# Tap products of a depthwise convolution on GpSimd, with its sums, layer norm and one load moved in the schedule

### What does this kernel compute?

```python
def conformer_conv_group(u_a, conv_dw_w, conv_dw_b, conv_ln_g, conv_ln_b):
    val = u_a[..., :CONV_CH]
    gate = u_a[..., CONV_CH:]
    a = val * jax.nn.sigmoid(gate)
    a = depthwise_conv_seq(a, conv_dw_w, conv_dw_b)     # 31 taps
    a = layernorm(a, conv_ln_g, conv_ln_b)
    return jax.nn.silu(a)

def reference(...):
    h = rmsnorm(x, norm1_g)
    u = h @ w_in
    a_out = conformer_conv_group(u[..., :2 * CONV_CH], ...)
    b_out = dilated_attention_group(u[..., 2 * CONV_CH:], q_norm_g, k_norm_g)
    x = x + concatenate([a_out, b_out]) @ w_out
    h2 = rmsnorm(x, norm2_g)
    return x + conv_ffn(h2, w_up, ffn_dw_w, ffn_dw_b, w_down)
```

### What does the change do?

The 24 tap products go from VectorE to GpSimd, which takes them in order, with the same waits: for the turned gated rows, and for the sum that read the buffer two products ago (there are two buffers). The sums stay on VectorE, at other units and done by unit 71 instead of 74; bias, both turns of layer norm and its turn back with Silu move from units 75, 76, 77 and 82 to 72, 73, 74 and 78. The slot made of the convolution's memory counts as free at unit 80 instead of 84, and the load of the residual rows is issued two chunks later.

```diff
-FREED = {S_KEYS: 54, S_MIXED: 60, S_PROBS: 2 * C_OUT - 4, S_CONV: 2 * C_OUT - 4,
+FREED = {S_KEYS: 54, S_MIXED: 60, S_PROBS: 2 * C_OUT - 4, S_CONV: 2 * C_OUT - 8,
...
-RESIDUAL_AFTER = C_OUT + 23
+RESIDUAL_AFTER = C_OUT + 25
...
-        CONV = {52: 1, 54: 1, 56: 1, 58: 1, 60: 1, 61: 1, 62: 1, 63: 1, 64: 2, 65: 2,
-                66: 1, 67: 1, 68: 1, 69: 1, 70: 2, 71: 3, 72: 1, 73: 1, 74: 1}
-        CONV_BIAS = (67, 75)
+        CONV = {52: 1, 53: 1, 54: 1, 55: 1, 56: 1, 57: 1, 58: 1, 59: 1, 60: 1, 61: 1, 62: 1, 63: 1,
+                66: 1, 67: 2, 68: 2, 69: 2, 70: 2, 71: 3}
+        CONV_BIAS = (67, 72)
...
-        LN_TURN, LN_BACK = (76, 77), 82
+        LN_TURN, LN_BACK = (73, 74), 78
...
-            def tap_products(n):
-
-                tile, part = divmod(n, 3)
-                if n % (3 * KC) == 0:
-                    dve.wait_ge(glu_t_ready, tile // KC + 1)
-                if n >= 2:
-                    dve.wait_ge(taps_summed, n - 1)
-                first = glu_t[:, tile, THIRD_Q * part:THIRD_Q * (part + 1)]
-                seen = bass.AP(first.tensor, first.offset, [first.ap[0], [1, THIRD_Q], [1, TAPS]])
-                weights = par[:, P_CW + TAPS * tile:P_CW + TAPS * (tile + 1)].unsqueeze(1).broadcast_to([P, THIRD_Q, TAPS])
-                v.tensor_tensor(tap_prod[:, n % 2], seen, weights, ALU.mult).then_inc(taps_made, 1)
-
             def conv_thirds(amount):
 
                 start = count["conv"]
                 count["conv"] += amount
-                tap_products(start)
                 for n in range(start, start + amount):
-                    if n + 1 < start + amount:
-                        tap_products(n + 1)
...
+        @block.gpsimd
+        def _(pool):
+            pool.wait_ge(params_in, 16)
+            for n in range(3 * CT):
+                tile, part = divmod(n, 3)
+                if n % (3 * KC) == 0:
+                    pool.wait_ge(glu_t_ready, tile // KC + 1)
+                if n >= 2:
+                    pool.wait_ge(taps_summed, n - 1)
+                first = glu_t[:, tile, THIRD_Q * part:THIRD_Q * (part + 1)]
+                seen = bass.AP(first.tensor, first.offset, [first.ap[0], [1, THIRD_Q], [1, TAPS]])
+                weights = par[:, P_CW + TAPS * tile:P_CW + TAPS * (tile + 1)].unsqueeze(1).broadcast_to([P, THIRD_Q, TAPS])
+                nc.gpsimd.tensor_tensor(tap_prod[:, n % 2], seen, weights, ALU.mult).then_inc(taps_made, 1)
```

### What does the profiler show before the change?

How to read it: one execution, slowest core, us unless ns; L and a number is a source line. 1 busy time by engine, 2 the same in 40 slices (tenths; PEclk the granted TensorE clock), 3 DMA queues, 4 the chain that set the end, 5 groups by cost and what they waited for, 6 DMA issues and landing times.

```text
span 677.2 us, 8297 instructions; the slowest of 8 cores (672.2 to 677.2 us)
## 1 busy us (share of the span) xinstructions
PE 657.1 (97%) x3048; PEld 445.5 (66%) x3048; DVE 558.2 (82%) x721; ACT 515.4 (76%) x782; POOL 0.2 (0%) x4
## 2 busy tenths in 40 slices
PE   9999999999999999999999999999999999999977
PEld 5877777774499996555666666666666666655543
DVE  3696974776889436799889999999999999998986
ACT  4696555674543676689888888999999999988874
POOL 0000000000000000000000000000000000000000
PEclk9999999999999998888888889999999999999989
DMA  8959573699999999899999999999999999999993
GB/s 218 328 205 302 185 248 125 180 337 344 347 342 346 320 316 334 266 346 354 334 314 327 331 346 343 345 324 337 345 345 342 331 334 343 342 345 344 322 344 111
DMA packets 30101, 208.09 MB, mean 307 GB/s; under 512 B 3499, under 2 KB 3627, under 8 KB 5675
## 3 DMA queue, kind: packets, MB, share of 16 engines
q1 hardware_dynamic: 30061, 207.56, 91.1%
HBM read 207.02 MB, written 0.52 MB: 306 GB/s over the span
## 4 chain that ended last, share of the span: by engine, by line
PE 50%; DVE 26%; ACT 10%; DMA 8%; issue 4%; SPq 1%; ACTq 0%; DVEq 0%
DVE w_low L924 15%; PE side L1245 8%; PE side L1247 8%; PE side L1246 8%; PE acc L1245 5%; PE acc L1247 5%; PE acc L1246 5%; ACT w_high L609 5%; DMA w_raw<-w_down_dram 5%; PE acc L1499 4%; DMA w_raw<-w_in_dram 4%; DVE tap_products L982 2%; DVE conv L994 2%; ACT up_conv L609 2%; DVE up_conv L1082 1%
## 5 line engine op out<-in xcount | busy, mean ns | idle before, releaser
L924 DVE TENSOR_TENSOR w_low<-w_raw,w_high 128x1024 fp32r<-128x1024 f32 x343 | 402.8, 1220 | 59.7 <-ACT w_high L609 58.8
L609 ACT ACTIVATE w_high<-w_raw 128x1024 fp32r<-128x1024 f32 (+1 forms) x345 | 352.6, 1059 | 73.6 <-PE acc L1247 37.8
L1245 PE MATMUL side<-w_high,h_high 128*66 128x512 f32 (+1 forms) x416 | 169.5, 407 | 1.9 <-DVE w_low L924 1.9
L1246 PE MATMUL side<-w_low,h_high 128*66 128x512 f32 (+1 forms) x416 | 168.2, 404 | 0.0
L1247 PE MATMUL side<-w_high,h_low 128*66 128x512 f32 (+1 forms) x416 | 168.1, 404 | 0.0
L1245 PEld LDWEIGHTS side<-w_high,h_high 128*66 128x66 f32 (+1 forms) x416 | 59.7, 144 | 43.0 <-DVE w_low L924 7.5
L1247 PEld LDWEIGHTS side<-w_high,h_low 128*66 128x66 f32 (+1 forms) x416 | 59.8, 144 | 40.1
L1499 PE MATMUL acc<-w_high,hidden_parts 128*128 128x512 f32 x176 | 75.2, 427 | 9.3 <-DVE w_low L924 9.1
L1246 PEld LDWEIGHTS side<-w_low,h_high 128*66 128x66 f32 (+1 forms) x416 | 59.8, 144 | 36.6
L1499 PE MATMUL acc<-w_low,hidden_parts 128*128 128x512 f32 x176 | 71.5, 406 | 0.0
L1499 PEld LDWEIGHTS acc<-w_high,hidden_parts 128*128 128x128 f32 x176 | 34.7, 197 | 26.0 <-DVE w_low L924 17.3
(11 more groups left out here) (154 smaller groups left out, 689.9 us busy)
## 6 DMA issues: line engine op xcount, KB each, us to landing
w_raw<-w_up_dram SPq DMA_DIRECT2D x88, 1024.0 KB, 15.7
w_raw<-w_down_dram SPq DMA_DIRECT2D x43, 1024.0 KB, 24.5
w_raw<-w_in_dram SPq DMA_DIRECT2D x39, 1024.0 KB, 12.5
w_raw<-w_out_dram SPq DMA_DIRECT2D x16, 1024.0 KB, 24.8
x_raw<-x_t_dram SPq DMA_DIRECT2D x8, 512.0 KB, 15.6
w_raw<-x_tok_dram SPq DMA_DIRECT2D x4, 1024.0 KB, 22.3
w_raw<-w_in_dram SPq DMA_DIRECT2D x2, 512.0 KB, 8.7
w_raw<-w_down_dram SPq DMA_DIRECT2D x2, 512.0 KB, 31.0
```

The lines of the kernel that those rows point to most:

```text
L609: return nc.scalar.activation(*args, **kwargs)
L924: v.tensor_tensor(low_half(n), raw(u // 2)[:, HALF * half:HALF * (half + 1)], high_half(n).bitcast(F32), ALU.subtract).then_inc(w_low_read ...
L1245: mm(bank, high(j), wh, start=first and j == 0, stop=False)
L1246: mm(bank, high(j), wl, start=False, stop=False)
```

### How long did it take before?

| | before |
|---|---|
| time, median of 3 runs | 678.85 us (675.99 to 730.61) |
| time of the profiled execution | 678.98 us |
| its span, slowest core | 677.2 us |
| spans of cores 0 to 3, granted clock | 675.3 to 677.2 us, 0.952 to 0.956 |
| spans of cores 4 to 7, granted clock | 672.2 to 673.1 us, 0.992 to 0.997 |
| TensorE (PE) busy | 657.1 us, 97% |
| VectorE (DVE) busy | 558.2 us, 82% |
| ScalarE (ACT) busy | 515.4 us, 76% |
| GpSimd (POOL) busy | 0.2 us |
| DMA | 208.09 MB, mean 307 GB/s |

### Faster or slower?

Change in run time: +0.26%.

The changed kernel took 678.94 us (median of 21 runs, 676.42 to 730.14), the one before 677.64 us (21 runs); disturbed runs, which the highest time is from, are left out of the ratios. The ratio is 1.0026 with a 95% interval of 1.0013 to 1.0038. By the ratio that is 1.8 us slower (0.0026 of 677.64 us), where 2.5 us less were forecast; inside the range and within 2%, but the wrong way.

A forecast was written before the change was run, and what follows sets the result against it. TensorE and DMA were taken as full during mixing, weight streaming as setting the end. Spared TensorE idle time, 1.36 us, and DMA loss, 2.4 us, not additive, gave 3.8 us at most, 2.5 expected: 676.3 us, range 670.5 to 683.5.

The forecast's parts named there:

- TensorE and the DMA engines full where the change acts: While TensorE mixes token rows: TensorE busy 48.99 of 50 us, DMA share 0.99, VectorE with 34.58 us limiting only in places.
- GpSimd's price: Tap products on GpSimd: estimated at twice VectorE's 857 ns, 1.7 us each, as no row gave it.
- The sums would end near 213 us instead of 222: Second half of the convolution: twelve GpSimd products at 1.7 us have about 20 us, so sums end near 213 us.
- The low part of the convolution would come some 12 us sooner: After layer norm: the convolution's low part, at 246.6 us before, comes some 12 us sooner and frees its slot earlier.
- The step that failed: From sums ending near 213 instead of 222 us, through earlier layer norm, to sparing most of TensorE's 1.36 us idle time.
- The 1.36 us idle time: TensorE near 240 to 260 us: most of its 1.36 us idle time is spared by the convolution's slot coming free earlier.
- The residual rows would win back part of 2.4 us: Residual rows two chunks later spare part of a 9.7 us load queue wait, behind which DMA lost 8% of 30 us.
- The strongest way to a slower kernel that was named: GpSimd products and VectorE subtractions hold each other up, 3 us a product: 688 us; slower by over 2% had chance 0.05.
- That mixing would wait for sums that wait for GpSimd: In that slower case: in-order VectorE waits 12 x 1.3 = 16 us more for products and mixing stalls, partly hidden by queued loads.

The follow-up runs named there:

- 28 filling products: The changed kernel with 28 products of 128 columns on TensorE ahead of its wait at the layer norm turn in unit 74: 687.60 us beside 682.18 before, 1.0064.

### Why was the prediction wrong?

The main cause of the outcome: the second of the two turns of the convolution for layer norm was moved to unit 74, where TensorE arrives at 214.9 us on core 3, but the last sum starts at 216.3 us and its bias follows. So TensorE, in order, waited 3.45 us with ready work behind that turn, and on seven of the eight cores was then granted half the clock for 3 to 7 us. The mixing and value products took 74.1 us instead of 69.3 us on core 3. The DMA share from 213 to 262 us fell from 0.96 to 0.89, and transfers lost there are not made up, since the DMA engines are full from there to 550 us (share 1.00). Two pairs of runs show it. On one chip, with the products on GpSimd and the old loads in both, the new units for sums, bias and layer norm took 681.16 us and the old ones 675.15 us. And with two sums of the changed kernel made earlier, in unit 65, and nothing else altered, the wait fell to 0.54 us, the clock stayed at 1.00, the DMA share was 1.00, and the kernel took 674.21 us beside 676.04 us for the one before (0.9973), against 678.94 beside 677.64 us (1.0026) for the change as made, on other chips.

Step by step:

- TensorE and the DMA engines full where the change acts, VectorE the limit only in places: right, and it should have been followed up. If TensorE is full, an item moved forward in its order is a danger, and the first thing to compare is when TensorE gets there.
- GpSimd's price, estimated at 1.7 us a product: 1.545 us in the median. Right.
- The sums would end near 213 us instead of 222, which is 28.4 us after the first mixing product: they ended 32.3 us after it, on core 0 (215.2 us) as on core 3 (217.2 us). This term was mis-sized by 3.9 us. It counted twelve products in a row; but there are two buffers, and with no sum in units 64 and 65 GpSimd stood idle for 4.74 and 1.40 us.
- The low part of the convolution would come some 12 us sooner: it came 9.2 us sooner on core 0 (237.33 instead of 246.57 us).
- The step that failed: the early end of the sums was set against their old end (222 us) and booked as a gain of TensorE time near 240 to 260 us; a wait at the moved turn was put at nothing, without a reason. The end had to be set against the time at which TensorE reaches that turn, 30.0 us after the first mixing product. The turn could start 1.2 us after the last sum had ended (218.35 - 217.19), so by an estimate the forecast end would have been in time with 0.4 us to spare, and the measured one was not. In its place came the 3.45 us wait and the low clock: TensorE in 213 to 262 us was busy for 43.88 us instead of 46.62 us, a part of it at half the clock.
- The 1.36 us idle time ahead of the value products at 247 us did go. In its place came 1.68 us ahead of the mixing products of unit 82: ScalarE now has a table load and the Silu work between the two halves of the fourth chunk of token rows. With two sums earlier and the turn back one unit later that wait vanished, but the time was no shorter beyond noise (0.9988, 0.9976 to 1.0000).
- The residual rows would win back part of 2.4 us that the DMA engines lost from 260 to 290 us: the wait of the load queue fell from 9.7 to 2.7 us, but the loss was read beside a clock of 0.81; on core 4 of the same execution, at 1.00, the share was 1.00 with a wait of 8.5 us, so there was nothing to win back there. Timed side by side, slot and residual rows put back cost 2.5 us, and the DMA share differed ahead of 260 us. That this is as much as had been counted is luck, and where TensorE hardly waited the load changes showed no gain.
- The strongest way to a slower kernel that was named: GpSimd and VectorE holding each other up, 3 us a product, 688 us. They do, 745 to 851 ns for a subtraction, but products on GpSimd with all else as before gave 0.9977. That mixing would wait for sums that wait for GpSimd was seen rightly, with the wrong reason: two buffers and the place of the sums, not the price of a product.

So a part of the gain forecast was there: products on GpSimd alone made the kernel 0.23% faster, the load changes 2.5 us in the presence of the wait. One place in TensorE's order took back more.

What stays open: the size of the slowdown, 1.0026 in the first timing and 0.9995 (0.9976 to 1.0015) on another chip; which of the two load changes is worth the 2.5 us; and why 28 filling products cost more time than their stretch on TensorE says.

### What carries over to other kernels?

In a schedule where every engine runs in order, moving a step up is right only if its input is ready when the consuming engine gets there. Compare the new ready time with the arrival time of the fullest engine, not with the old ready time. With two buffers between a slow producer and a consumer, the consumer's schedule is the producer's: GpSimd stood idle for 4.74 us at a gap of the sums, and for 2.07 us when two sums were put into it. A wait of TensorE of a few us costs more than its length where the clock falls with it. Where loads are the limit, the DMA share behind the wait shows that it costs something, but only between kernels with the same order of loads. And a loss read from a window at a low clock is checked on a core at the full one before it is booked.

### What did the runs show of the hardware?

- After 3.43 to 3.48 us of idle time of TensorE ahead of the moved turn the granted clock fell to 0.50 on 31 of 32 cores, in the four profiles that had this wait; core 6 of one profile waited 3.45 us and stayed at 1.00. After up to 1.74 us it fell on none of eight cores, nor in a wait of about the same length filled with products. In the first profile of the changed kernel it came back after about 7 us on core 3 and about 3.5 us on core 0. The same idle time so costs nothing, 1.6 or 2.8 us of TensorE time on top.
- A GpSimd product took up to 3.24 us instead of 1.545 us where VectorE did work with two operands in SBUF, and two subtractions of VectorE beside a product of 1.97 us took 2.68 us instead of 1.41 us: both sides are held up. On VectorE this came to 3.1 us in the subtractions and bias tables.
- 128-column fp32 products of the identity took 6.42 us for 28 calls and 3.29 us for 14, about 0.23 us a call, shown as two records each.
